# A decoder layer on eight cores: two norms with their sums spread first and their roots taken on the wide result

**Profiler page.** The page is one execution under the profiler, slowest core; times in us unless marked ns, Lnnn a source line. Parts: engine busy times, 40 slices in busy tenths (PEclk is TensorE's granted clock), DMA queues, the critical chain, the costliest instruction groups (busy, mean ns, idle before and its releaser), DMA issues.

```text
span 306.7 us, 5147 instructions; the slowest of 8 cores (305.4 to 306.7 us)
## 1 busy us (share of the span) xinstructions
PE 297.7 (97%) x2021; PEld 267.8 (87%) x2021; DVE 182.9 (60%) x363; ACT 119.2 (39%) x220; POOL 66.3 (22%) x70
## 2 busy tenths in 40 slices
PE   8899999999999999999999999999999999999991
PEld 7788888988888899979989999999999999999791
DVE  1694893553481638577613129875977759594343
ACT  3984524204031132607433335534345342541152
POOL 1699950300550506220020210000000000000000
PEclk9999999999999999999999999999999999999997
DMA  6999875211000009969499999999999999700001
GB/s 192 336 289 312 276 252 161 70 67 73 0 1 2 0 0 188 329 192 345 157 272 274 321 324 354 349 303 309 346 339 342 344 330 315 283 4 0 2 0 68
DMA packets 17897, 62.27 MB, mean 203 GB/s; under 512 B 2129, under 2 KB 2513, under 8 KB 17874
## 3 DMA queue, kind: packets, MB, share of 16 engines
q1 hardware_dynamic: 17152, 60.31, 60.4%
q10 hardware_dynamic: 722, 1.64, 2.8%
HBM read 61.42 MB, written 0.53 MB: 202 GB/s over the span
## 4 chain that ended last, share of the span: by engine, by line
PE 93%; DMA 2%; DVE 1%; ACT 1%; issue 0%; POOLq 0%; SPq 0%; POOL 0%; ACTq 0%; DVEq 0%
PE B L867 20%; PE B L1101 13%; PE B L803 6%; PE B L804 5%; PE B L805 5%; PE B L1061 5%; PE B L780 4%; PE B L778 4%; PE B L779 4%; PE B L1134 3%; PE B L1133 3%; PE B L1135 3%; DMA ring<-w_x_in 2%; PE B L840 2%; PE B L768 2%; PE B L759 1%
## 5 line engine op out<-in xcount | busy, mean ns | idle before, releaser
L867 PE MATMUL B<-u,ring 128*128 128x128 f32 x272 | 33.2, 275 | 0.0
L867 PEld LDWEIGHTS B<-u,ring 128*128 128x128 f32 x272 | 31.8, 192 | 0.1
L1101 PEld LDWEIGHTS B<-u,ring 128*128 128x128 f32 x256 | 30.8, 190 | 1.2
L1101 PE MATMUL B<-u,ring 128*128 128x130 f32 x256 | 31.1, 274 | 0.0
L803 PE MATMUL B<-uh,sp_hi 128*128 128x512 f32 (+1 forms) x80 | 30.3, 379 | 0.0
L804 PE MATMUL B<-ul,sp_hi 128*128 128x512 f32 (+1 forms) x80 | 29.8, 373 | 0.0
L805 PE MATMUL B<-uh,sp_lo 128*128 128x512 f32 (+1 forms) x80 | 29.8, 372 | 0.0
L520 ACT ACTIVATE sp_hi<-ring 128x1024 fp32r<-128x1024 f32 x20 | 20.9, 1053 | 22.2 <-DMA ring<-w_D_in 14.4
L505 POOL TENSOR_TENSOR stats<-stats 128x1 f32<-128x1 f32 x2 | 0.4, 194 | 122.2 <-ACT gated L711 114.8
L1212 DVE TENSOR_TENSOR sp_lo<-ring,sp_hi 128x1024 fp32r<-128x1024 f32 x20 | 26.5, 1340 | 0.0
L867 PE MATMUL B<-u_own,ring 128*128 128x130 f32 x192 | 23.7, 277 | 0.0
(11 more groups left out here) (280 smaller groups left out, 643.2 us busy)
## 6 DMA issues: line engine op xcount, KB each, us to landing
ring<-w_W_in SPq DMA_DIRECT2D x17, 512.0 KB, 10.7
ring<-w_U_in SPq DMA_DIRECT2D x16, 512.0 KB, 10.4
ring<-w_D_in SPq DMA_DIRECT2D x14, 512.0 KB, 9.1
ring<-w_O_in SPq DMA_DIRECT2D x8, 512.0 KB, 5.4
gt_raw<-w_T_in SPq DMA_DIRECT2D x8, 512.0 KB, 9.7
ring<-w_x_in SPq DMA_DIRECT2D x7, 512.0 KB, 11.8
ring_extra<-w_U_in SPq DMA_DIRECT2D x6, 512.0 KB, 8.8
ring_extra<-w_W_in SPq DMA_DIRECT2D x5, 512.0 KB, 10.1
```

The costliest lines, as they stand in the source:

```text
L867: mm = nc.tensor.matmul(dst, w[:, P * k:P * k + P], rhs(k), start=(k == 0), stop=(k == KT - 1))
L1101: mm = nc.tensor.matmul(B[A_BANK[i % 3]][:, 0:OH], slot(unit)[:, P * k:P * k + P], u2[:, k, :], start=(k == 0), stop=(k == KT - 1))
```

**Old kernel.**

| what | before |
|---|---|
| time, median of 3 runs | 309.37 us (309.31 to 342.36) |
| the profiled execution's own time | 308.52 us |
| its span on the slowest core | 306.7 us |
| spans of the eight cores | 305.4 to 306.7 us |
| mean granted TensorE clock | 0.992 to 0.997 of full speed |
| VectorE busy | 182.9 us, 60% |
| ScalarE busy | 119.2 us, 39% |
| GpSimd busy | 66.3 us, 22% |
| DMA, mean over the span | 62.27 MB at 203 GB/s |

**Task.**

```python
def rmsnorm(x, g):
    return x * lax.rsqrt(jnp.mean(x * x, axis=-1, keepdims=True) + EPS) * g

def reference(x, p, ...):
    u = rmsnorm(x, g_mix)                       # the first norm
    hq, hf, hi, hg, aq, ak, av = split(u @ w_in)
    # hgrn2: o = gated linear recurrence of (hq, hf, hi), 4 heads of 128
    o = o * lax.rsqrt(jnp.mean(o * o, axis=-1, keepdims=True) + EPS)   # the heads' norm
    y_hg = (o * norm_g).reshape(S, 512) * jax.nn.sigmoid(hg)
    y_at = sliding_window_attention(aq, ak, av, sinks)
    h = x + concatenate([y_hg, y_at]) @ w_out
    h = h + conv_ffn(rmsnorm(h, g_ffn), w_up, conv_w, conv_b, w_down)
    h = h + sigmoid(rmsnorm(h, g_ple) @ w_ple_gate) * (p @ w_ple_up)
    return rmsnorm(h, g_final)
```

**Modification.** For the first norm and the heads' norm the sum over partitions and the spread become one product with a matrix of equal entries (1/1024 for the first norm, in a high and a low float32r part; ones for the heads, in float32). The result is the sum on every partition. ScalarE takes the reciprocal square root of that wide result with its activation function, and VectorE refines it by one Newton step. The columns, the diagonals and GpSimd's powers of these two norms are gone. The first norm's product moves from the first forget projection to the second K projection. The heads' gain, sign and factor of a half go into the normed output; the gate's sigmoid is multiplied in last.

```diff
-            pool.wait_ge(s["rstd_step"], 1)
-            nc.gpsimd.tensor_tensor(rstd_col[:, :], rstd_col[:, :], neg_half..., ALU.pow)
-            pool.wait_ge(s["o_mean"], 2)
-            nc.gpsimd.tensor_tensor(o_col..., o_col..., neg_half..., ALU.pow)
...
 ScalarE, after the V evictions
+            act.wait_ge(s["sq_step"], KT - 1)
+            nc.scalar.activation(sum_hi[:, :], sq_sum[:, :], ACT.Copy).then_inc(s["sum_hi_ready"], 1)
+            split_high(("Z", 1))
+            act.wait_ge(s["consts_ready"], 2)
+            act.wait_ge(s["masks_ready"], 1)
+            for half in range(2):
+                c = halves(half)
+                act.wait_ge(s["spread"], half + 1)
+                nc.scalar.activation(R[:, c], B[2 + half][:, :], ACT.Abs_reciprocal_sqrt, bias=eps_col).then_inc(s["root_ready"], 1)
+                act.wait_ge(s["root_ready"], half + 1)
+                nc.scalar.activation(sq[:, 0, c], R[:, c], ACT.Copy, scale=-0.5).then_inc(s["half_ready"], 1)
...
 ScalarE, ahead of the attention output
+            for n in range(2):
+                act.wait_ge(s["o_summed"], n + 1)
+                nc.scalar.activation(o_inv[:, 2 * n:2 * n + 2, :], pair(4 + n), ACT.Abs_reciprocal_sqrt, scale=1.0 / P,
+                                     bias=eps_col).then_inc(s["o_root"], 1)
...
 TensorE, the first norm
-            for t in range(NT):
-                mm = nc.tensor.matmul(B[3][:, t:t + 1], sq_sum[:, P * t:P * t + P], ones[:, 0:1], start=True, stop=True)
-            mm.then_inc(s["summed"], 1)
+            def spread_sums():
+                pe.wait_ge(s["consts_ready"], 2)
+                pe.wait_ge(s["sum_lo_ready"], 1)
+                for half in range(2):
+                    nc.tensor.matmul(B[2 + half][:, :], mean_r[:, :], sum_hi[:, halves(half)], start=True, stop=False)
+                    nc.tensor.matmul(B[2 + half][:, :], mean_r[:, :], sum_lo[:, halves(half)], start=False,
+                                     stop=True).then_inc(s["spread"], 1)
             for n in range(2):
-                project(("K", n), [B[n][:, 0:KEYS]], [slice(0, KEYS)]).then_inc(s["split_used"], 1)
+                project(("K", n), [B[n][:, 0:KEYS]], [slice(0, KEYS)],
+                        spread_sums if n else None).then_inc(s["split_used"], 1)
-            def spread_rstd():
-                for half in range(2):
-                    pe.wait_ge(s["diag_ready"], half + 1)
-                    nc.tensor.matmul(B[2 + half][:, :], ones_r[:, :], dg_hi[:, halves(half)], start=True, stop=False)
-                    nc.tensor.matmul(B[2 + half][:, :], ones_r[:, :], dg_lo[:, halves(half)], start=False,
-                                     stop=True).then_inc(s["spread"], 1)
-            forget(0, spread_rstd)
+            forget(0)
...
 TensorE, the heads' norm
             def sum_squares(n):
-                pe.wait_ge(s["zg_ready"], 1)
-                pe.wait_ge(s["o_squared"], n + 1)
-                for a in (2 * n, 2 * n + 1):
-                    nc.tensor.matmul(B[2][:, a:a + 1], osq[:, a, 0:P], ones[:, 0:1], start=True, stop=True)
-                    mm = nc.tensor.matmul(B[2][0:HALO, HH + a:HH + a + 1], osq[:, a, P:OH], ones[:, 0:1], start=True,
-                                          stop=True)
-                mm.then_inc(s["o_summed"], 1)
+                pe.wait_ge(s["o_out"], n + 1)
+                nc.tensor.matmul(pair(4 + n), ones[:, :], osq[:, 2 * n:2 * n + 2, :], start=True,
+                                 stop=True).then_inc(s["o_summed"], 1)
             sum_squares(0)
+            sum_squares(1)
...  (the embedding product)
-            sum_squares(1)
-            def spread_o_rstd():
-                nc.tensor.matmul(B[2][:, 0:HH * HALO], ones[0:HALO, :], o_dg_halo[:, :, :], start=True, stop=True)
-                for n in range(2):
-                    nc.tensor.matmul(B[3 - n][:, 2 * P * n:2 * P * n + 2 * P], ones[:, :], o_dg[:, 2 * n:2 * n + 2, :],
-                                     start=True, stop=True).then_inc(s["o_spread"], 1)
             def attention_part(n):
-                if n == 2:
-                    pe.wait_ge(s["o_out"], 2)
+                if n >= 2:
+                    pe.wait_ge(s["o_step"], 3 * (n - 2) + 2)
             attention_part(0)
             attention_part(1)
-            spread_o_rstd()
...
 VectorE, the first norm
+            dve.wait_ge(s["sum_hi_ready"], 1)
+            nc.vector.tensor_tensor(sum_lo[:, :], sq_sum[:, :], sum_hi[:, :].bitcast(F32),
+                                    ALU.subtract).then_inc(s["sum_lo_ready"], 1)
             split_low(("Z", 1))
-            (ones_r, rstd_hi, rstd_lo, then four diagonal parts of 128x512 and two copies of the spread into R)
             for half in range(2):
+                nc.vector.tensor_tensor(sq_sum[:, c], R[:, c], R[:, c], ALU.mult)
+                nc.vector.scalar_tensor_tensor(out=sq_sum[:, c], in0=mean, scalar=EPS, in1=sq_sum[:, c], op0=ALU.add, op1=ALU.mult)
+                nc.vector.scalar_tensor_tensor(out=R[:, c], in0=sq_sum[:, c], scalar=-3.0, in1=sq[:, 0, c], op0=ALU.add, op1=ALU.mult)
...
 VectorE, the heads' norm
+            for n in range(2):
+                nc.vector.tensor_tensor(osq[:, c, :], o_inv[:, c, :], o_inv[:, c, :], ALU.mult)
+                nc.vector.scalar_tensor_tensor(out=osq[:, c, :], in0=pair(4 + n), scalar=P * EPS, in1=osq[:, c, :], ...)
+                nc.vector.scalar_tensor_tensor(out=o_inv[:, c, :], in0=osq[:, c, :], scalar=-3.0 * P, in1=o_inv[:, c, :], ...)
             for a in range(HH):
-                out=o_sb[:, a, :], in0=sg[:, a, :], scalar=vec(HGG, a), in1=o_sb[:, a, :]
+                out=o_sb[:, a, :], in0=o_inv[:, a, :], scalar=hgg[:, a:a + 1], in1=o_sb[:, a, :]
+            gate_scaled(1)
+            for n in range(2):
+                c = slice(0, 3) if n == 0 else slice(3, HH)
+                dve.wait_ge(s["sig_g"], n + 1)
+                y = nc.vector.tensor_tensor(yT[:, c, :], o_sb[:, c, :], sg[:, c, :], ALU.mult)
+            y.then_inc(s["y_hg"], 1)
```

More of the change, by code:

```diff
@@ L124, in trunk_kernel @@
         ones = sb(ctx, "ones", [P, P])
-        ones_r = sb(ctx, "ones_r", [P, P], F32R)
+        mean_r = sb(ctx, "mean_r", [P, P], F32R)
         neg_half = sb(ctx, "neg_half", [P, 1])
@@ L188, in trunk_kernel @@
             with ExitStack() as inner:
-                dg_hi = sb(inner, "dg_hi", [P, S], F32R)
-                dg_lo = sb(inner, "dg_lo", [P, S], F32R)
+                sum_hi = sb(inner, "sum_hi", [P, S], F32R)
+                sum_lo = sb(inner, "sum_lo", [P, S], F32R)
             pad_sq = sb(scope, "pad_sq", [P, 2, S])
             sq_sum = sb(scope, "sq_sum", [P, S])
-            rstd_col = sb(scope, "rstd_col", [P, NT])
-            rstd_hi = sb(scope, "rstd_hi", [P, NT], F32R)
-            rstd_lo = sb(scope, "rstd_lo", [P, NT])
         with ExitStack() as scope:
@@ L241, in trunk_kernel @@
                 o_sb = sb(inner, "o_sb", [P, HH, OH])
-                o_col = sb(inner, "o_col", [P, 2, HH])
-                o_dg = sb(inner, "o_dg", [P, HH, P])
-                o_dg_halo = sb(inner, "o_dg_halo", [HALO, HH, HALO])
+                hgg = sb(inner, "hgg", [P, HH])
+                o_inv = sb(inner, "o_inv", [P, HH, OH])
                 pT = sb(inner, "pT", [P, PK, P])
@@ L274, in trunk_kernel @@
         gain = ring[:, UNIT:UNIT + NGAIN]
+        eps_col = stats[:, 14:15]
         def piece(kind, n):
@@ L284, in trunk_kernel @@
             x_kept squared sq_step u_hi u_lo w_hi w_lo early_down_in gate_w_in gate_w_hi gate_w_lo split_used whole_used
-            v_done v_out_act v_out_dve summed rstd_step rstd_in diag_ready spread rstd_ready
+            v_done v_out_act v_out_dve consts_ready sum_hi_ready sum_lo_ready spread root_ready half_ready rstd_step rstd_ready
             keys_out av_turned av_out z_ready sig f_ready k_ready own_kept kd_ready kd_turned
@@ L291, in trunk_kernel @@
             attended y_att
-            zg_ready sig_g o_ready o_out o_squared o_summed o_mean o_rstd o_diag o_spread o_gated y_own y_hg
+            zg_ready sig_g o_ready o_out o_squared o_summed o_root o_step o_normed y_hg
             p_hi p_lo embed_out h1_ready u2_ready sq2_ready sq2_step h1_summed mean2 rstd2 diag2 spread2 R2_ready
@@ L460, in _ @@
                                             ALU.add).then_inc(s["sq_step"], 1)
-            pool.wait_ge(s["rstd_step"], 1)
-            nc.gpsimd.tensor_tensor(rstd_col[:, :], rstd_col[:, :], neg_half[:, :].to_broadcast([P, NT]),
-                                    ALU.pow).then_inc(s["rstd_in"], 1)
             for a in range(HH):
@@ L486, in _ @@
                                         ALU.mult).then_inc(s["k_level"], 1)
-            pool.wait_ge(s["o_mean"], 2)
-            nc.gpsimd.tensor_tensor(o_col[:, :, :].rearrange("p a c -> p (a c)"),
-                                    o_col[:, :, :].rearrange("p a c -> p (a c)"),
```

(67 more changed lines are left out.)

**Effect.** The kernel now needs 1.1% less time.

The kernel after takes 305.72 us, median of 4 runs, beside 309.34 us of the kernel before in the same comparison. The ratio is 0.9886 with a 95% interval of 0.9858 to 0.9914: faster, by 3.6 us, and within 2%. One run of each kernel was much slower, 342.36 us before and 325.36 us after, and the ratio leaves these two out. The prediction was 305.7 us.

The account below looks back on a forecast made before the run. TensorE was taken to bound the kernel end to end, busy for 97%. Removed work of 5.0 us less 1.1 us added gave 3.9 us, taken as 3.7 us for overlap: 309.4 - 3.7 = 305.7 us, range 304.6 to 307.2 us.

Parts of the forecast that it names:

- column sums of the first norm: First norm, between last V and first K product: removing these one-column TensorE products was to save 1.8 us.
- heads' sums, old less new: Heads' norm: removed column sums of 1.3 + 0.8 us, against 1.1 us for two added f32 products of 260 columns.
- spread of the heads' roots: Heads' norm, on TensorE: removing the spread was to save 1.1 us, counted for its wide part.
- overlap of the busy times: Over all TensorE groups: pipeline drain overlaps the next group, so net 3.9 us was taken as 3.7 us.
- The bet on hidden work: Both norms: high copy and low part take 2.3 us against about 3.5 us available; roots, Newton steps and table loads hidden.
- the weight stream: Later in the kernel: weight stream, not TensorE, sets the pace and the gain vanishes, 309.4 us; no separate chance given.

**Why the prediction was right.**

**The main cause.** The kernel became faster because about 3.7 us of TensorE work left a stretch in which TensorE never waits. With the removed products put back as dead work and everything else of the change kept, full-clock cores took 307.65 us, where the kernel after took 302.35 and the kernel before 306.05 on the same chip; counted from the last V product, ahead of which the spans scatter, it is 256.0 us beside 251.1. So the gain lies in those products and not in the shorter route of the factors through GpSimd and VectorE.

**What bounds it.** The forecast took TensorE to be the bound in both stages, and that held. TensorE is 97% busy before and after, and on one core with equal starts each removed piece shifts all that follows: 1.7 us at the first K product, 2.45 us at the attention output, 3.7 us at the end (306.7 to 303.0).

**The terms of the sum.** The forecast took the busy time of each removed group, less that of the new wide sums, and took off 0.2 us because busy times overlap. By the starts of instructions in the timelines of one core, in us:

| term | forecast | measured |
|---|---|---|
| column sums of the first norm | 1.8 | 1.70 |
| heads' sums, old less new | 2.1 - 1.1 = 1.0 | 0.66 |
| spread of the heads' roots | 1.1 | 1.28 |
| first K product, followed in 0.12 us and not 0.21 | - | 0.09 |
| overlap of the busy times | -0.2 | in the starts already |
| sum | 3.7 | 3.73 |

These were the right terms, but three sizes were off, and that the sum comes out within 0.1 us is in part luck: the errors of single terms are up to 0.34 us, and they cancel each other and the 0.2 us taken off. The term of the first norm was 0.1 us too large. The heads' term was 0.34 us too large. The narrow sums cost 0.76 us per pair of heads, 1.5 us in all and not 2.1; the busy times of short groups overlap their neighbours. The new sums of both pairs stand where the old ones of the first pair stood, and there nothing is saved: 1.11 us pass from the first sum to the second embedding product, before and after. The 0.66 us are those of the second pair of heads, where the gap from the last embedding product to the attention output fell from 0.99 to 0.33 us. The spread's term was 0.18 us too small: its wide part took 0.96 us (162.40 to 163.36) and not 1.1, but the two halo records in front of it, 0.32 us, were not in the sum.

**The bet on hidden work.** The forecast said that the high copy and low part of the sums would be done 2.3 us after ScalarE's last eviction of a V block, and that TensorE would ask for them 3.5 us after it. On that core (core 5) ScalarE's last eviction ends at 52.16 us, the low part at 54.36 us and the spread begins at 55.66 us: 2.2 and 3.5 us after it, so there are 1.3 us of room. The factor of the first norm is complete at 62.6 us and first read for a forget gate at 70.2 us. The heads' output, normed and gated, is ready at 159.1 us; TensorE reaches it about 2.4 us later, since its first output block ends at 162.4 us and the eight records of it that read that output take 0.9 us. ScalarE has four table loads of 1.28 us in these two stages where before it had two; the new ones start at 56.4 and 150.3 us, between the sum and the root, and are inside the room just told. The Trainium skill ("ScalarE: Activation LUTs", section "What ACT_TABLE_LOAD costs") gives about 1283 ns for such a load; the trace agrees with 1.28 us.

The forecast named the weight stream as the mild way in which the gain could vanish. On core 5 ScalarE waits 30.2 us in all for down-projection weights to arrive, where before it waited 25.2 us, yet the three waits that TensorE has on this core, 1.2, 0.8 and 0.2 us, are for other things.

**One part or both.** With the change made to the first norm alone the full-clock spans fell by 1.95 us, and with the change made to the heads' norm alone by 2.05 us, together 4.0 beside 3.7 of the whole. Counted from the last V product, where the scatter is smaller, these are 1.9 and 1.8 us beside 3.8. Neither part carries the whole.

**What to carry to other kernels.**

Where one engine is busy without a gap, sum its work by the starts of the instructions on either side, not by the busy column, and then check each new dependence for room; for this change the starts add up to the measured 3.7 us within 0.1 us. Starts also find the scatter: when a span varies ahead of the changed stage, count from the last instruction before that stage, which here narrowed 1.3 us of scatter over eight cores to 0.3 us. Price a narrow TensorE product by its stationary tile: a sum into one column costs the same as a sum spread over 128 columns, so the wide form, which also saves the later spread, is the cheaper one for TensorE even though it does 128 times the arithmetic. For the heads, the narrow sums and the spread cost 1.52 + 1.28 us, and the wide sums about 0.9 us (1.52 less the 0.66 saved). Moving the root to wide tiles made ScalarE and VectorE busier by 6.8 and 2.3 us, and that was free only because the results were wanted 1.3 us or more after they were ready.

**What the runs showed of the hardware.**

Eight float32 products with a 128x128 stationary tile, 16 records, take 1.70 us with 1 moving column and 1.70 us with 128: 0.106 us a record. The Trainium skill ("TensorE: Matmul & The Clock Gate", section "LDWEIGHTS (loading the stationary operand)") puts a weight load at the number of stationary columns over 1.2 in nanoseconds, which is 107 ns for 128 columns; the measured cadence agrees. Records whose stationary tile has only 2 columns follow faster: two of them took 0.12 us (151.81 to 151.93 us in the kernel with the products put back), while two with 128 columns took 0.21 us (151.17 to 151.38 us), and 0.31 us (151.50 to 151.81 us) when they came behind two of the narrow ones.

Differences between kernels were the same at 0.995 and 0.92 within 0.7 us. That agrees with where the clock fell: with the kernel after, a core whose mean was 0.92 had a granted clock of 1.00 from 50 to 165 us, where the change lies, and 0.81 only from 200 us on. A core whose mean was 0.84 had 0.81 from 50 to 165 us, and there the products put back cost 6.1 us of span and not the 4.85 us of the cores at 0.92.
